# A hybrid decoder block on eight cores: fills of V and K and the attention laced into one stream of matmuls over three chunks

### What does this kernel compute?

```python
h = rms_norm(x, norm_mix_w)                       # x: 512 x 1024
proj = h @ w_in                                   # 13 column groups, fp32
(gq, gk, gv, gz, ga, gb, fq, fk, fv, ff, fo, mga, mgb) = split(proj)
# A: gated DeltaNet, 8 heads x 128: causal conv (4 taps) + silu on q, k, v, l2-normed q, k,
#    per-head decay, chunked delta rule (a triangular solve in each chunk), gated RMSNorm
o_a = gated_delta_rule_chunked(cq, ck, cv, g, beta)
o_a = rms(o_a) * gdn_norm_w * silu(gz)
# B: forgetting attention, 16 heads x 64: causal softmax with a cumulative log-forget bias
sc = q_i @ k.T * d ** -0.5 + c_i[:, None] - cum_k[None, :]
o_b = (softmax(where(mask, sc, -inf)) @ v) * sigmoid(fo)
y = sigmoid(mga) * (o_a @ w_branch_a) + sigmoid(mgb) * (o_b @ w_branch_b)
x = x + y @ w_out
x = x + (silu(h2 @ w_gate) * (h2 @ w_up)) @ w_down    # h2 = rms_norm(x, norm_ffn_w), D_FF 2816
out = rms_norm(x, norm_final_w)
```

### What was edited?

V is filled first, then K, one unit of K ahead of the pair of heads that needs it, and each pair's score, turn and product with V stand between the steps of the next unit of K. The one stream (`parts`) is dealt out over the points of chunks 0 to 2 by the shares of FILLS. VectorE, ScalarE and GpSimd serve the stream's events at the same points. Attention's buffers no longer lie over activations of the first stage's end but have places of their own; so `spare` has 1 block instead of 4, `raw_late` has 8 instead of 5, and the slots are renumbered: 1 spare, 4 of kv of the first two chunks, 4 of K and V, then 15 that come free with the last fill. The pairs run one after another through one PSUM bank (6), with bank 7 for K. In chunk 3 the own blocks are dealt out as 2, 1, 8, 8 over the first four points instead of 0, 1, 1, 11; the 8 of point 2 stand ahead of the turn of the q k product.

```diff
-    fills = [item("fk", n, narrow(w_in, FK + n * P)) for n in range(KT)]
-    fills += [wide_item("fv", n, (w_in, FV)) for n in range(D // WIDE)]
+    fills = [wide_item("fv", n, (w_in, FV)) for n in range(D // WIDE)]
+    NV = len(fills)
+    fills += [item("fk", n, narrow(w_in, FK + n * P)) for n in range(KT)]
...
+    parts = [("fill", n, TT * 3 * KT) for n in range(NV)] + [("fill", NV, 3 * KT)]
+    for m in range(NP):
+        if m < NP - 1:
+            n = NV + 1 + m
+            parts += [("fill", n, 6), ("score", m, 1), ("fill", n, 13), ("turn", m, 1), ("fill", n, 5), ("pv", m, 1)]
+        else:
+            parts += [("score", m, 1), ("turn", m, 1), ("pv", m, 1)]
+    COST = dict(fv=1, fk=2, score=13, turn=8, pv=8)
...
+    SHARES = (FILLS,) * LAST
+    quota = [share * sum(cost for cost, _ in stream) / sum(map(sum, SHARES)) for some in SHARES for share in some]
...
-    OWN_FILLS = (0, 1, 1, 11, 0, 1, 0, 1, 0, 1, 3, 2, 9, 0)
-    ATT = {(FOX, 0): (0,), (FOX, 2): (1, 2), (FOX, 3): (3,), (FOX, 4): (4,), (FOX, 6): (5,), (FOX, 8): (6,),
-           (FOX, 10): (7,), (FOX, 12): (8,), (FOX, 13): (9,)}
+    OWN_FILLS = (2, 1, 8, 8, 0, 0, 0, 1, 0, 0, 2, 2, 6, 0)
...
-        spare = keep("spare", [P, 4, UNIT])
+        spare = keep("spare", [P, 1, UNIT])
+        probs = keep("probs", [P, 2, T])
+        pT = keep("pT", [P, 2, T])
+        bT = keep("bT", [P, KT, OWN])
+        inv = keep("inv", [P, 2, P])
+        sums = keep("sums", [P, 3 * NP])
...
-            raw_late = part.enter_context(nc.sbuf_tensor("raw_late", [P, 5, UNIT], F32))
-            probs = part.enter_context(nc.sbuf_tensor("probs", [P, 2, T], F32))
-            pT = part.enter_context(nc.sbuf_tensor("pT", [P, 2, T], F32))
-            bT = part.enter_context(nc.sbuf_tensor("bT", [P, KT, OWN], F32))
-            inv = part.enter_context(nc.sbuf_tensor("inv", [P, 2, P], F32))
-            sums = part.enter_context(nc.sbuf_tensor("sums", [P, 3 * NP], F32))
+            raw_late = part.enter_context(nc.sbuf_tensor("raw_late", [P, 8, UNIT], F32))
...
-        KT_POS, VN_POS = (20, 22, 24, 26), (21, 23, 25, 34)
+        KT_POS, VN_POS = (5, 7, 24, 26), (6, 8, 25, 30)
...
                 post_done(eng, post_was[i])
-            if n < 4:
+            if n < 1:
                 return
-            if n < 8:
-                eng.wait_ge(ks_done, 2 * ((n - 4) // 2 + 1))
-            elif n < 20:
-                eng.wait_ge(block_done, NBLOCK)
+            if n < 5:
+                eng.wait_ge(ks_done, 2 * ((n - 1) // 2 + 1))
             elif n in KT_POS:
                 eng.wait_ge(score_done, 2 * KT_POS.index(n) + 2)
             elif n in VN_POS:
                 eng.wait_ge(pv_done, 2 * VN_POS.index(n) + 2)
+            elif n < 24:
+                eng.wait_ge(block_done, NBLOCK)
+                if n == 9:
+                    eng.wait_ge(own_split, 3)
             elif n < 29:
+                eng.wait_ge(score_done, NP)
+            elif n == 29:
+                eng.wait_ge(probs_turned, NP)
+            elif n < 32:
+                eng.wait_ge(pv_done, NP)
+            elif n < 34:
                 eng.wait_ge(ks_done, 2 * LAST)
-            elif n < 31:
-                eng.wait_ge(score_done, NP)
-            elif n < 33:
+            elif n < 36:
                 eng.wait_ge(D_done, 2 * TT)
...
-            for b in range(BASE_RAW, NBLOCK):
+            for b in range(BASE_RAW, ALONE + 11):
                 load(b)
-            for i in range(NPOST):
+            for i in range(3):
+                load_post(i)
+            for b in range(ALONE + 11, NBLOCK):
+                load(b)
+            for i in range(3, NPOST):
                 load_post(i)
...
+            def take_fill(b):
+
+                for i, it in enumerate(fills):
+                    if it.last == b:
+                        act.wait_ge(block_done, b + 1)
+                        if it.kind == "fk":
+                            act.activation(kT[:, it.n, :], ps[:, 7, :], ACT.Copy).then_inc(fill_taken, 1)
+                        else:
+                            for s in range(2):
+                                act.activation(vn[:, it.n, s * T:(s + 1) * T], ps[:, 6 + s, :], ACT.Copy)\
+                                    .then_inc(fill_taken, 1)
+                highs(ahead_of(b))
...
+            def serve(c, *js):
+                for kind, n, _ in events(c, *js):
+                    if kind == "block":
+                        take_fill(n)
+                    if kind == "score":
+                        weigh(n)
+                    if kind == "turn":
+                        take_turned(n)
...
+            def serve(c, *js):
+                for kind, n, _ in events(c, *js):
+                    if kind == "score":
+                        least(n)
+                    if kind == "pv":
+                        gated(n)
+
+            def serve_row(c, row):
+
+                for kind, n, at in events(c, 3):
+                    if min(BS - 1, 2 + at // ROW_COST) == row:
+                        if kind == "score":
+                            least(n)
+                        if kind == "pv":
+                            gated(n)
+
+            QK_ROW, ROW_COST = 3, 8
...
+            def fill_pass(i):
+
+                it = fills[i]
+                if it.kind == "fk":
+                    pe.wait_ge(fill_taken, 2 * NV + it.n)
+                    yield from narrow_unit(7, it.first)
+                else:
+                    yield from token_rows(lambda at: ps[:, 6 + at // 2, at % 2 * WIDE:(at % 2 + 1) * WIDE],
+                                          it.first, range(TT), 2 * it.n)
+
+            def score(m):
+
+                pe.wait_ge(fill_taken, 2 * NV + m + 1)
+                if m == 0:
+                    pe.wait_ge(head_ready, 4)
+                    pe.wait_ge(cum_ready, 3)
+                past(pe, b_mul, 2 * m)
+                pe.matmul(ps[:, 6, :], qbd[:, m, :], kT[:, m, :], start=True, stop=False)
+                pe.matmul(ps[:, 6, :], head_of[:, m, :], cumn_hi[:, :], start=False, stop=False)
+                pe.matmul(ps[:, 6, :], head_of[:, m, :], cumn_lo[:, :], start=False, stop=False)
+                pe.matmul(ps[:, 6, T - P:T], ident_b[:, :], mask_b[:, :], start=False, stop=True)\
+                    .then_inc(score_done, 1)
+
+            def turn_probs(m):
+
+                pe.wait_ge(inv_ready, m + 1)
+                for t in range(TT):
+                    last = pe.matmul(ps[:, 6, t * P:(t + 1) * P], probs[:, m % 2, t * P:(t + 1) * P],
+                                     inv[:, m % 2, :], start=True, stop=True)
+                last.then_inc(probs_turned, 1)
+
+            def weigh_values(m):
+
+                pe.wait_ge(pT_ready, m + 1)
+                for t in range(TT):
+                    at = t * WIDE + m % 2 * P
+                    last = pe.matmul(ps[:, 6, 0:P], vn[:, m // 2, at:at + P],
+                                     pT[:, m % 2, t * P:(t + 1) * P], start=(t == 0), stop=(t == TT - 1))
+                last.then_inc(pv_done, 1)
+
+            def steps():
+
+                passes = [fill_pass(i) for i in range(len(fills))]
+                for kind, n, count in parts:
+                    if kind == "fill":
+                        for _ in range(count):
+                            yield next(passes[n])
                     else:
+                        yield dict(score=score, turn=turn_probs, pv=weigh_values)[kind](n)
+
+            filling = steps()
...
-                        pe.wait_ge(pT_ready, NP)
+                        pe.wait_ge(fill_taken, 2 * NV + KT)
...
-                n = c * len(FILLS) + j
-                while n < len(quota) and spent[0] < quota[n] - 1e-6:
-                    cost = next(filling, None)
-                    if cost is None:
-                        break
-                    spent[0] += cost
-                for m in ATT.get((c, j), ()):
-                    if m == 0:
-                        pe.wait_ge(fill_taken, KT + 2 * (D // WIDE))
-                        pe.wait_ge(head_ready, 4)
-                        pe.wait_ge(cum_ready, 3)
-                    attend(m)
+                while c < LAST and spent[0] < points[c * len(FILLS) + j][0]:
+                    next(filling)
+                    spent[0] += 1
```

More of the change, by code:

```diff
@@ L165, in hybrid_block @@
     FILLS = (10, 20, 70, 110, 8, 12, 8, 12, 8, 12, 8, 8, 8, 14)
[L166 to L169, removed]
+    parts = [("fill", n, TT * 3 * KT) for n in range(NV)] + [("fill", NV, 3 * KT)]
[6 more added lines that the diff above has]
+    COST = dict(fv=1, fk=2, score=13, turn=8, pv=8)
+    stream, begun = [], [0] * len(fills)
+    for kind, n, steps in parts:
+        for _ in range(steps):
+            event = (kind, n)
+            if kind == "fill":
+                it = fills[n]
+                begun[n] += 1
+                whole = 3 * KT * (1 if it.kind == "fk" else TT)
```

(164 more changed lines are left out.)

6 lines of the change are left out of this document (removed).

### What does the profiler show before the change?

One profiled execution on the slowest core, in us unless ns is written; L12 is line 12 of the kernel. 1 busy time (PEld: TensorE's weight loads), 2 busy tenths in 40 slices (PEclk: granted clock), 3 DMA queues, 4 the chain that ended last, 5 costly groups with the idle time before them and its releaser, 6 DMA issues.

```text
span 547.0 us, 7442 instructions; the slowest of 8 cores (539.5 to 547.0 us)
## 1 busy us (share of the span) xinstructions
PE 481.1 (88%) x2822; PEld 354.6 (65%) x2822; DVE 244.2 (45%) x674; ACT 181.8 (33%) x306; POOL 132.3 (24%) x102
## 2 busy tenths in 40 slices
PE   1699999999889999999999777998499998999654
PEld 1578688888758888899999646777347632333111
DVE  1645657687968711477013655235952232011001
ACT  4538456576644233322331222233042321100000
POOL 5512213464852531144310102010400010000000
PEclk9989999999978999999999866899889999999998
DMA  7693237757561331112802692119568699999991
GB/s 204 156 267 82 81 87 184 173 142 194 156 148 30 93 100 40 40 40 77 270 1 78 169 331 78 34 49 311 186 186 314 191 286 324 301 318 320 337 341 61
DMA packets 69412, 92.72 MB, mean 170 GB/s; under 512 B 6145, under 2 KB 49266, under 8 KB 69378
## 3 DMA queue, kind: packets, MB, share of 16 engines
q1 hardware_dynamic: 69378, 92.27, 56.2%
HBM read 91.99 MB, written 0.26 MB: 169 GB/s over the span
## 4 chain that ended last, share of the span: by engine, by line
PE 68%; issue 15%; DVE 7%; SPq 3%; DMA 3%; ACT 2%; POOL 1%; POOLq 0%; DVEq 0%; ACTq 0%
PE ps L1519 23%; PE ps L1559 13%; PE ps L1537 11%; PE ps L1681 8%; PE ps L1490 4%; PE ps L1655 2%; DMA alog<-in_a_log 2%; PE ps L1604 1%; PE ps L1671 1%; PE ps L1664 1%; PE ps L1873 1%; DMA raw<-in_w_in 1%; PE ps L1507 1%; SPq L701 1%; PE ps L1619 1%
## 5 line engine op out<-in xcount | busy, mean ns | idle before, releaser
L755 POOL TENSOR_TENSOR w_lo<-raw,w_hi 128x1024 fp32r<-128x1024 f32 x22 | 55.9, 2542 | 95.9 <-ACT w_hi L868 95.9
L1519 PE MATMUL ps<-hl,w_hi 128*128 128x512 f32 x224 | 71.5, 399 | 1.0 <-DVE hl L1126 1.0
L1537 PE MATMUL ps<-w_hi,hl 128*128 128x256 f32 x280 | 52.7, 287 | 2.3 <-ACT vn L966 2.3
L1150 DVE SCALAR_TENSOR_TENSOR cv<-ps,prm,cv 128x511 f32<-128x511 f32 (+5 forms) x72 | 43.9, 614 | 16.1 <-ACT cv L899 14.0
L1519 PE MATMUL ps<-hl,ext_hi 128*128 128x512 f32 x160 | 49.8, 392 | 0.0
L1519 PEld LDWEIGHTS ps<-hl,w_hi 128*128 128x128 f32 x224 | 42.1, 191 | 10.7 <-POOL w_lo L755 1.2
L1537 PEld LDWEIGHTS ps<-w_hi,hl 128*128 128x128 f32 x280 | 43.8, 191 | 3.5 <-issue 3.3
L1519 PE MATMUL ps<-hl,w_lo 128*128 128x512 f32 x112 | 44.7, 399 | 0.0
L1537 PE MATMUL ps<-w_lo,hl 128*128 128x256 f32 x140 | 39.8, 284 | 0.0
L868 ACT ACTIVATE w_hi<-raw 128x1024 fp32r<-128x1024 f32 x25 | 26.5, 1060 | 28.3 <-PE ps L1537 16.4
L1519 PEld LDWEIGHTS ps<-hl,ext_hi 128*128 128x128 f32 x160 | 29.5, 188 | 5.9
(11 more groups left out here) (343 smaller groups left out, 911.0 us busy)
## 6 DMA issues: line engine op xcount, KB each, us to landing
raw<-in_w_in SPq DMA_DIRECT2D x40, 512.0 KB, 5.3
raw_ext<-in_w_in SPq DMA_DIRECT2D x12, 512.0 KB, 6.2
raw_head<-in_w_in SPq DMA_DIRECT2D x7, 512.0 KB, 5.0
raw_late<-in_w_in SPq DMA_DIRECT2D x5, 512.0 KB, 8.6
x_nat<-in_x SPq DMA_DIRECT2D x4, 512.0 KB, 7.3
spare<-in_w_in SPq DMA_DIRECT2D x4, 512.0 KB, 8.9
kv<-in_w_in SPq DMA_DIRECT2D x4, 512.0 KB, 7.0
raw_w<-in_w_in SPq DMA_DIRECT2D x4, 512.0 KB, 14.2
```

The costliest lines, as they stand in the source:

```text
L755: pool.tensor_tensor(split_of(n, 1), raw_of(n), split_of(n, 0), ALU.subtract)\
L1150: last = dve.scalar_tensor_tensor(out=cv[:, u % 2, tap:n], in0=src[:, 0:n - tap], scalar=prm[:, col:col + 1], in1=cv[:, u % 2, tap:n], op0 ...
L1519: last = pe.matmul(ps[:, bank, :], slot(b, wl, k * P, P), hl[:, k, xl, :], start=(k, n) == (0, 0), stop=(k, n) == (KT - 1, 2))
L1537: last = pe.matmul(dst(at), hl[:, k, xl, t * P:(t + 1) * P], slot(first + s, wl, n * WIDE, WIDE), start=(s, n, m) == (0, 0, 0) and at % 2 ...
```

### How long did it take before?

| | before |
|---|---|
| time, median of 3 runs | 552.65 us (551.2 to 553.36) |
| profiled execution, its own time | 548.73 us |
| profiled execution, span of its slowest core | 547.0 us (the cores: 539.5 to 547.0) |
| mean granted TensorE clock of that core | 0.950 |
| busy: PE, PEld, DVE, ACT, POOL | 481.1, 354.6, 244.2, 181.8, 132.3 us |
| moved by DMA | 92.72 MB, mean 170 GB/s |

### What was predicted before the run?

The prediction took TensorE to bound the kernel where it has fills, with the DMA queue a close second bound. It took 11 us from attention and 5 from own blocks, 16 us, off 552.65 to 537, and predicted 536 us, range 526 to 548.

### Did it help?

Run time went down by 0.78%.

The changed kernel takes 549.24 us (median of 13 runs, 545.53 to 582.29) against 552.65 us before: a ratio of 0.9922 with a 95% interval of 0.9901 to 0.9944. That is 0.8% faster, clear of the noise, where 3% had been forecast, and it lies above the range that was given.

The account below looks back on a forecast made before the run.

Parts of the forecast that it names:

- Gain in attention's chunk: Attention's chunk, 302 to 342 us: fills laid between attention's steps return 11 us, at best the missing 19.2 us.
- The fear that each late minimum stops the stream: Attention's steps wait in program order on VectorE and ScalarE; in the slower case each of eight heads stops it 4 us.
- Gain from the own blocks: Last chunk, 382 to 402 us: 19 instead of 13 own blocks run under the rows, 5.7 us, counted as 5.
- Start of the sum: The 16 us of gains were taken off the measured 552.65 us, giving 537.
- Transfers: Late weight loads: final landing at 517 us plus 11 gives span 528 against 547.0, allowing 19 us, 3 us slack.
- The opening of the slots: Most slots open when the last fill is done, about 12 us before the third chunk ends, near 345 us.
- 105 blocks at 1.64 us: Late loads after the slots open: 524 KB blocks at 320 GB/s take 172 us.

### Why was the prediction wrong?

The kernel got 0.8% faster, 552.65 to 549.24 us, where 536 us (526 to 548) had been predicted. The main cause: after the change the end is set by the DMA queue, and this can't load most of the late weights before the last fill of K ends, since they go into buffers that the fills still use. With 43 of the 44 gate and up blocks loaded by half (11.3 MB less, all matmuls kept) the changed kernel took 517.18 us (one execution) and the kernel before 535.93 and 537.34 us: the change is worth 19.4 us where the loads don't bind, and with all loads 16 of them are hidden behind the transfers.

- Gain in attention's chunk. The prediction laid fills between attention's steps and counted 11 us for it, of 19.2 us that TensorE had missed there in 40. Right: the chunk took 75.5 us on the slowest core before and 64.7 after (74.0 and 64.7 in the median of the eight). The last chunk of the delta rule, chunk 3, begins 13.5 us earlier on the slowest cores (367.83 us against 381.29) and 12.7 us earlier in the median. TensorE was busy 38.5 of 40 us at a clock of 1.00, where it had been busy 29.6 us at 0.74 and 0.67, worth 20.8 us at full clock. So it was not all latency between the engines, as the prediction had it: 10.4 of the 19.2 us were idle time, the other 8.8 us the lower clock in the busy time. The fear that each late minimum stops the stream came to little: on the slowest core no wait of TensorE for a step of attention is longer than 0.7 us.
- Gain from the own blocks (weights against the core's own 64 tokens, more of them put early in chunk 3), predicted 5 us. Right: from the start of chunk 3 to the last turn before the output projection seven of the eight cores take 69.7 us, and 75.0 to 75.4 us with the own blocks dealt out as before. None of it shows at the end with all loads (from the opening of the slots to the end 181.9 to 188.0 us with the old order, 184.4 to 192.4 with the new); with the gate and up blocks loaded by half, the time from the start of chunk 3 to the end is 4 to 5 us shorter with the new order.
- Start of the sum. The two gains were taken off 552.65 us, as if the engines set that time. They didn't: with the gate and up blocks loaded by half the kernel before took 16 us less. On the slowest core TensorE's waits for loads after 415 us add up to 12.3 us before the change and 25.4 us after it, so 13 us of what the engines gained went into longer waits.
- Transfers. The prediction set the end of the late loads plus 11 us as a second bound, and had it allow 19 us of gain with 3 us of slack. This step failed, in two terms. The opening of the slots, the moment from which most late loads can start, was put near 345 us. It was 356.08 us on the slowest core, 12 us before chunk 3 begins, as had been counted; but the prediction's own gain put chunk 3 at 381.3 - 11 = 370 us, and 12 us before that is 358, not 345. And 105 blocks at 1.64 us, a rate of 320 GB/s, were put at 172 us. They took 356 to 537 us, 181 us, for the mean rate over that time is 307 GB/s, and the residual rows and the final norm's weights stand in the same queue. The row from which the 320 came was also read too well: it has 191 GB/s in the slice from 424 to 438 us, and 286 to 341 only in the seven slices behind it. 356 + 181 + 11.5 = 548.5 us is the measured span; with the numbers of the prediction it was 528. Of the 20 us between them 11 are the opening and 9 the transfers.
- The bound itself had been named, and with its terms right it would have given no gain on the slowest core (548.5 us against 547.0). That the end follows it was shown by opening the slots later, on the last product with V, with no engine's work touched: the first late block went out 8.4 us later in the median of the cores, the span grew by 9.9 us (6.5 us in the median of the cores at a clock of 0.955 or more over all executions), and the kernel took 560.03 to 565.65 us.
- Why anything is left of the gain: the kernel before loaded the first buffer that the last fill frees at 304 us, but the loads came in pieces, as the slots came free; from 302 to 402 us it moved 15.9 MB against 14.9 MB after the change. The changed kernel then moves 319 GB/s where the one before moves 262, and by 430 us it leads by 0.6 MB, or 2 us, in the median of the cores. That this makes up the 3.4 us is not shown. The prediction's sum doesn't give them either: with the right terms its bound gives no gain, so that the kernel came out faster at all, as forecast, was luck. The Trainium skill's page "Perfetto Trace Analysis", section Optimization Strategy, says that interleaving the regimes of a kernel may help when the most contended engine changes over time; the trace agrees for TensorE (38.5 busy us of 40), and shows the price here, for the last fill then ended at 356 us instead of 304 and the transfers behind it with it.

A remedy did not come out. With K filled two more units ahead the loads began 6.5 us earlier, and on cores at a clock of 0.961 and more the spans fell to 526.7 to 536.0 us; but three pairs of heads then run with no fill beside them, TensorE's clock was at 0.50 for 25 us on two cores, and the kernel took 555 us. Whether the slots can be opened earlier without that was not tried: the largest of them lie over the activations, which every fill reads.

### What carries over to other kernels?

When work is moved later to fill another engine's gaps, ask which buffers it holds, and what waits to be loaded into them: here 105 blocks of 0.5 MB waited for the last fill. Put the moved work's new end into the same sum as the gain, so that both bounds are reckoned on one time line, and price the queue by the mean rate of its longest full stretch, not by a good slice. To see whether a gain is hidden, take bytes away from both kernels and compare those two.

### What did the runs show of the hardware?

With all eight cores loading, blocks of 512 and 256 KB came at 305 to 312 GB/s over more than 100 us, with the DMA engines' share at 0.98 and more, on the slowest core of the kernel before and of the changed one. The Trainium skill's page "HBM Reference", section Specifications (TRN2), gives about 358 GB/s to each core of a pair when both load; the rates here stay below that, with 342 GB/s as the highest mean over a stretch of 30 us in the changed kernel.

The granted clock can differ between cores that run the same program in one execution. In the changed kernel core 3 was busy 10.0 of 10 us from 250 to 260 us, then 8.05 of 10 us, and from 270 to 275 us it ran at 0.50, 1.2 of 2.4 GHz. Core 0, busy 8.06 of 10 us from 260 to 270 us, stayed at 1.00. From 229 to 303 us four of the eight cores were at 1.00, and the four others at 0.91 with as many busy us (69.8).
